# Another order of the small first loads and of the late modulation slabs in an eight-core transformer layer

## The diff under test

The load of the unit matrix goes ahead of the first slab on GpSimd's queue. Six small loads go ahead of the first two token tiles on SyncE's. The modulation jobs 8 to 16 get other places in the list of jobs.

```diff
-    behind = {("halo", 0): 16, ("halo", 1): 17, ("halo", 2): 18, ("g", 0): 19, ("g", 1): 12, ("conv", 0): 13, ("conv", 2): 14, ("conv", 4): 15,
-              ("conv", 6): 8, ("outproj", 0): 9, ("outproj", 1): 10, ("outproj", 2): 11}
+    behind = {("halo", 0): [16], ("halo", 1): [17], ("halo", 2): [18], ("g", 0): [19, 12], ("g", 1): [13, 14], ("conv", 0): [15],
+              ("conv", 2): [8], ("conv", 3): [9], ("conv", 5): [10], ("conv", 6): [11]}
 
     def slab(kind, n, src, cols):
         jobs.append((kind, n, src, KC, cols))
-        if (kind, n) in behind:
-            mod(behind[kind, n])
+        for m in behind.get((kind, n), []):
+            mod(m)
...
+            pool.dma_start(out=identb[:], in_=consts_d[:, 0, :]).then_inc(ident_in, 16)
             load(0)
-            pool.dma_start(out=identb[:], in_=consts_d[:, 0, :]).then_inc(ident_in, 16)
...
-            for x in range(2):
-                load_xt(x)
             for dst, src in ((pick[:], pick_d), (bmT[:].rearrange("p n j -> p (n j)"), bmodT), (flags[:], flags_d), (mask[:], mask_d), (sel[:], sel_d),
                              (glagb[:], glag_d.partition_broadcast(128))):
                 sp.dma_start(out=dst, in_=src).then_inc(small2, 16)
+            for x in range(2):
+                load_xt(x)
```

## The program it belongs to

```python
mx = silu(c) @ w_mod + b_mod             # six vectors of 2048: sh1 sc1 gt1 sh2 sc2 gt2
hx = modulate(rmsnorm(x, norm1_g), sh1, sc1)
q, k, v, g, lf, lb, cb, cc, cx = split_proj(hx @ w_in)
o_x = gla_bidir(q, k, v, la_f, la_b, s_f, s_b)          # states start from the context's
mix = mix_output(o_x, g, cb, cc, cx, conv_grid, conv_w, gla_g, w_out)
x_next = x + gt1 * mix
h2 = modulate(rmsnorm(x_next, norm2_g), sh2, sc2)
x_next = x_next + gt2 * swiglu(h2, w_ffn_gate, w_ffn_up, w_ffn_down)
x = rmsnorm(x_next, final_g)
```

## The kernel as it stood

| What | Value |
|---|---|
| Median of 3 runs | 1772.63 us (1768.4 to 2038.32) |
| Profiled execution | 1772.3 us, span 1770.8 us |
| TensorE busy (matmul) | 1624.8 us, 92% of the span |
| VectorE, ScalarE, GpSimd busy | 494.0, 379.2, 276.6 us |
| Chain that ended last | PE 81%, DMA 9%, DVE 4%, ACT 3%, issue 2% |
| First matmul of the query slab | at 102.67 us, after 9.90 us of waiting for that slab |
| Last matmul of g1, first of the first convolution slab | at 486.3 and 490.4 us |

### Its profile

The page is one execution under the profiler, slowest core; times in us unless marked ns, Lnnn a source line. Parts: engine busy times, 40 slices in busy tenths (PEclk is TensorE's granted clock), DMA queues, the critical chain, the costliest instruction groups (busy, mean ns, idle before and its releaser), DMA issues.

```text
span 1770.8 us, 21714 instructions; the slowest of 8 cores (1756.5 to 1770.8 us)
## 1 busy us (share of the span) xinstructions
PE 1624.8 (92%) x8242; PEld 770.6 (44%) x8242; DVE 494.0 (28%) x862; ACT 379.2 (21%) x710; POOL 276.6 (16%) x251
## 2 busy tenths in 40 slices
PE   1468889998899997998999999999999999999996
PEld 1334344454554543444444444444444444444442
DVE  1312223215565452225211121100221111220047
ACT  1411143329943320114110000011001000000124
POOL 1000000000000000343000053000252000450036
PEclk8579899999999998999999999999999999999998
DMA  9799892574385669776578345343254442354423
GB/s 165 188 166 161 159 223 51 96 125 82 68 148 95 121 120 252 148 125 142 109 125 158 67 77 107 54 89 69 43 98 84 89 82 38 72 97 94 84 73 154
DMA packets 51145, 199.09 MB, mean 112 GB/s; under 512 B 3436, under 2 KB 3812, under 8 KB 47588
## 3 DMA queue, kind: packets, MB, share of 16 engines
q0 software_dynamic: 43568, 159.59, 51.0%
q1 hardware_dynamic: 7476, 38.12, 6.2%
HBM read 348.10 MB, written 8.39 MB: 201 GB/s over the span
## 4 chain that ended last, share of the span: by engine, by line
PE 81%; DMA 9%; DVE 4%; ACT 3%; issue 2%; POOL 0%; DVEq 0%; POOLq 0%; SPq 0%; ACTq 0%
PE psf L416 54%; PE psf L780 14%; DMA xt<-xs 5%; PE psf L423 4%; PE psf L769 3%; DMA slab<-w_in 2%; DMA slab<-w_out 2%; PE psf L746 2%; ACT junkbc L795 1%; PE psf L463 1%; DVE xn L1067 1%; PE psf L473 1%; DVE kf L1214 1%; PE psf L529 0%; ACT L868 0%
## 5 line engine op out<-in xcount | busy, mean ns | idle before, releaser
L416 PE MATMUL psf<-h2T,slab 128*128 128x512 bf16 x2688 | 582.0, 379 | 0.0
L416 PEld LDWEIGHTS psf<-h2T,slab 128*128 128x128 bf16 x2688 | 262.7, 98 | 319.2 <-issue 4.0
L1504 POOL TENSOR_TENSOR xres<-xres,etmp 128x512 f32<-128x512 f32 x160 | 213.1, 1337 | 257.2 <-DVE etmp L1315 250.6
L1053 ACT ACTIVATE sgate<-psf 128x512 bf16<-128x512 f32 x88 | 52.5, 597 | 779.6 <-PE psf L416 761.2
L1315 DVE TENSOR_TENSOR etmp<-psf,bc 128x512 f32<-128x512 f32 x160 | 110.0, 690 | 279.5 <-PE psf L780 174.0
L780 PE MATMUL psf<-slab,hT_lo 128*128 128x512 bf16 x768 | 181.4, 379 | 0.0
L416 PE MATMUL psf<-hxT,slab 128*128 128x512 bf16 x768 | 172.6, 382 | 0.0
L1476 DVE TENSOR_TENSOR hT_lo<-psf,sgate 128x512 bf16<-128x512 f32 x64 | 44.2, 691 | 335.6 <-PE psf L416 335.6
L780 PEld LDWEIGHTS psf<-slab,hT_lo 128*128 128x128 bf16 x768 | 75.2, 98 | 90.6
L416 PEld LDWEIGHTS psf<-hxT,slab 128*128 128x128 bf16 x768 | 74.8, 99 | 87.6 <-issue 4.9
L780 PE MATMUL psf<-slab,hT_hi 128*128 128x512 bf16 x384 | 98.5, 379 | 0.0
(11 more groups left out here) (202 smaller groups left out, 1292.2 us busy)
## 6 DMA issues: line engine op xcount, KB each, us to landing
slab<-w_mod POOLq DMA_DIRECT2D x24, 2048.0 KB, 21.4
slab<-w_ffn_gate POOLq DMA_DIRECT2D x11, 2048.0 KB, 13.8
slab<-w_ffn_up POOLq DMA_DIRECT2D x11, 2048.0 KB, 13.5
slab<-w_in POOLq DMA_DIRECT2D x9, 2048.0 KB, 21.1
slab<-w_ffn_down POOLq DMA_DIRECT2D x12, 1536.0 KB, 10.5
xt<-xs SPq DMA_DIRECT2D x16, 1024.0 KB, 8.2
slab<-w_conv POOLq DMA_DIRECT2D x8, 1536.0 KB, 13.7
xres<-xs SPq DMA_DIRECT2D x8, 1024.0 KB, 15.6
```

What stands on the lines that cost most here:

```text
L416: ins = pe.matmul(ps, lhsT=lhs(k), rhs=rhs(k), start=(k == 0), stop=(k == KC - 1))
L1053: act.activation(out=sgate[:, c, half * 512:(half + 1) * 512], in_=B.of(kind, n, j)[:], func=AF.Silu).then_inc(A.sem, A.tick(kind, n, j))
L1504: pool.tensor_tensor(out=x, in0=x, in1=etmp[added[0] % 2][:], op=ALU.add).then_inc(G.sem, G.tick("res", added[0]))
```

## Expected

The prediction took TensorE to set the pace, with slabs having to come in behind it. Waits of 17 us plus 5 for the clock minus 2 from the units gave +20 on 1772.6, so 1792 us, range 1779 to 1803.

## On the chip

Run time went up by 1.7%.

| What | Before | After |
|---|---|---|
| Median of 3 runs | 1772.63 us | 1800.44 us (1798.01 to 1802.81) |
| Ratio to before | | 1.0169, 95% interval 1.0126 to 1.0212 |
| Span of the profiled execution | 1770.8 us | 1801.3 us |
| TensorE busy (matmul) | 1624.8 us | 1632.5 us |

The kernel became slower by 27.8 us by these medians and by 30 by the ratio, whose interval reaches just past 1.02.

What follows compares the result with a forecast made beforehand.

Steps and rivals of the forecast that it cites:

- Both loads exposed: At g1's slab and the first convolution slab: each load starts only when g0's or g1's last group ends.
- 17 us of waits: Before g1 and the first convolution: new TensorE waits of 10 + 7 us for the two slabs.
- landings of 15 and 12 us: Time taken for g1's 2 MB slab and the first convolution's 1.5 MB slab to load.
- 5 us of cover: TensorE work during each exposed load: two modulation jobs of 1.0 us and an estimated 3 us of units.
- 5 us for the slower clock behind the waits: After the two slab waits: lower granted clock loses some 3 us after one such wait, about 5 for two.
- 2 us back from the attention units: During the slab waits: attention units drain meanwhile and may return 2 us.
- The order of the first loads, put at 0: Front, SyncE queue: same bytes in another order, query slab starts within 3 us of today, cost 0.
- The output slabs, put at 0: Output slabs: three jobs fewer between them, but their one wait's load is issued at the same point, 0.
- the forecast of 20: Whole kernel: 17 + 5 - 2 = +20 us on 1772.6.
- the likeliest outcome by the forecast: Whole kernel: time within 2% of before, chance 0.88; slower by over 2% 0.09, faster by over 2% 0.03.
- The strongest way to the other side: Not slower: unit backlog covers the loads almost fully, query slab comes 8 us earlier, ending at about 1771 us.

## Afterwards

### Why the prediction was right, and eight microseconds low

The main cause is a load that lost its cover. With three places for slabs, a slab is issued when the job three before it in the list is through on TensorE. Two modulation jobs of 1.0 us between g0 and g1 make g0 itself that third job, so g1's slab goes out at the end of g0 and not at its start (436.81 us into the span, not 388.56), and TensorE waits 13.6 us for it; two behind g1 make it wait 10.4 us for the first convolution slab. The pairs alone, put into the old kernel, gave a ratio of 1.0148 (1.0130 to 1.0166) of the change's 1.0169; the first of them alone 1.0087 (1.0066 to 1.0109).

- **Both loads exposed: right.** The prediction said that g1's slab and the first convolution slab could be issued only when the long job before them had ended. Both waits are there on all eight cores, 9.4 to 14.0 us and 6.5 to 10.4 us.
- **17 us of waits: too low, 24.0 measured.** It took landings of 15 and 12 us and 5 us of cover for each. The slowest core's landings took 17.3 and 14.2 us with two further slabs issued behind each and the DMA engines full (share 1.02), TensorE had 4.0 us left before each wait, and its first matmul came 0.25 us behind the landing. This is the mis-sized term: 4.5 us of the 7.0 are the landings and 2.0 the cover. The row that was nearest in kind, the query slab with two slabs behind it (17.2 us), was to hand and was rounded down; and the profile's page of before gives the nine `w_in` slabs, g1's kind, a median of 21.1 us to landing, where the 13.8 us taken as the landing alone is that of the feed-forward slabs.
- **5 us for the slower clock behind the waits: too low, about 8.3.** After the wait of 13.6 us the granted clock was 0.50 of full speed, the 1.2 GHz level, for 4 us and then a mixture with the full one (0.78); the first group took 6.28 us for 3.57. The page "TensorE: Matmul & The Clock Gate" of the Trainium skill (Part 1, The two states you'll see) gives an idle array half the clock until it has been busy again; the 0.50 here agrees.
- **2 us back from the attention units, which were to drain during the waits: about 0.3.** Their waits for one operand (kf) were 10.5 us before and 10.1 after.
- **The order of the first loads, put at 0: right.** The first tile lands at 38 to 40 us on the slowest cores instead of 17, but the order of the loads alone gave a ratio of 1.0010 (0.9999 to 1.0021). The tiles share the DMA engines, about nine tenths busy in the first 44 us, with three slabs; on the token queue the small loads cost about the same time in front of the first two tiles as behind them (32.2 us for the first tile with them in front, 30.7 for the third with them behind the first two). In the Trainium skill, "Trainium Kernel Development and Optimization" (Key Constraints) says that transfers from all issuing queues run on the same 16 DMA engines and that issuing from several only saves issue time; the 1.5 us by which the query slab moved is in keeping with that.
- **The output slabs, put at 0: right in the sum, not in how.** The wait for the first output slab was taken to stay. On the slowest core it became one for the last convolution slab, which now shares its time with a modulation slab and the residual tiles (31.6 us to land, 8.1 us waited). With the late modulation jobs moved alone and no pair, 9.0 us of waiting stood in place of 9.2 and the ratio was 1.0002 (0.9991 to 1.0012).
- **The moved jobs were not counted.** Two modulation jobs more in g1 and conv0 cost 4.1 us there, and 6.9 us came back behind conv0, where jobs are missing. That is little in the total; for reading the stages it matters.

The two profiled executions lie 30.5 us apart. Against them the forecast of 20 was short by 7.0 in the waits, 3.3 in the clock, 1.7 in the units and 1.2 at the front, and long by 2.8 in the moved jobs and what else came back behind conv0. So the mechanism was right, and the median of 1800.4 us stayed in the range of 1779 to 1803, near its upper end; that the time stayed within 2%, the likeliest outcome by the forecast, is only just borne out (ratio 1.0169, interval up to 1.0212).

The strongest way to the other side, backlog that covers the loads and a front 8 us earlier, did not come: 4.0 us were covered each time, and the front was 1.2 us later in the profile.

### What to carry to other kernels

When slabs rotate through a few places, the lead of a load is the work between it and the job that held its place, counted in jobs: every short job put between two long ones takes a place and with it the lead of the next long job. Before moving such jobs, write down for each slab which job it replaces and how many microseconds of TensorE lie between; a lead shorter than the landing under load is a wait, and the clock behind it added about a third of the wait here (8.3 to 24.0 us). The order of the small first loads was worth nothing that could be measured here, with the DMA engines about nine tenths busy meanwhile.

### What the runs showed of the hardware that was not expected

An exposed load did not cost all cores the same. In the run with one pair, cores 0 to 7 waited 9.7, 13.2, 13.8, 9.7, 9.1, 13.0, 9.9 and 13.4 us for g1's slab: in each pair of neighbours (0 and 1, 2 and 3, and so on) one waited under 10 us and the other 13 or more. With both pairs in the old kernel it was nearly so again (13.4, 9.3, 10.1, 14.1, 13.6, 9.2, 9.3, 13.1); after the whole change the two were closer (12.0, 13.6, 9.4, 12.6, 13.7, 10.1, 14.0, 11.3). In all three it was the core that reached the end of g0 later that waited longer. The kernel before shows the like at its one late wait, for the first output slab: 9.2, 3.9, 3.5, 7.9, 8.0, 4.0, 8.3 and 3.8 us. The time of the kernel is that of the slowest core, so the longer wait counts. The two cores of a pair may draw on something in common; no run here isolates it.
